# A transformer block on eight cores: last w_kv slab in two transfers, four buffers for own x tiles, state kept in front of a tile's decay

**Profiler page.** The page is one execution under the profiler, slowest core; times in us unless marked ns, Lnnn a source line. Parts: engine busy times, 40 slices in busy tenths (PEclk is TensorE's granted clock), DMA queues, the critical chain, the costliest instruction groups (busy, mean ns, idle before and its releaser), DMA issues.

```text
span 1713.1 us, 21740 instructions; the slowest of 8 cores (1692.5 to 1713.1 us)
## 1 busy us (share of the span) xinstructions
PE 1622.3 (95%) x8110; PEld 755.5 (44%) x8110; DVE 552.5 (32%) x942; ACT 345.0 (20%) x686; POOL 284.8 (17%) x251
## 2 busy tenths in 40 slices
PE   2589999999999999999999999999999999999997
PEld 2333344444444544444444444444444444444443
DVE  2356651496255522244110220110220011220047
ACT  4410570265232311133001001000001000000124
POOL 1000000000000002332000351000450000540048
PEclk9987779999999999999999999999999999999999
DMA  9999493966698796773987254533455342455433
GB/s 231 192 168 161 148 182 58 152 105 123 112 147 137 122 234 135 126 120 76 146 148 123 50 92 83 96 64 60 74 99 85 63 87 37 74 100 97 71 89 160
DMA packets 50534, 198.29 MB, mean 116 GB/s; under 512 B 2656, under 2 KB 2816, under 8 KB 46976
## 3 DMA queue, kind: packets, MB, share of 16 engines
q0 software_dynamic: 43952, 159.56, 56.5%
q1 hardware_dynamic: 6480, 37.35, 6.3%
HBM read 348.06 MB, written 8.39 MB: 208 GB/s over the span
## 4 chain that ended last, share of the span: by engine, by line
PE 81%; DMA 9%; DVE 4%; issue 2%; POOL 2%; ACT 1%; POOLq 0%; DVEq 0%; ACTq 0%; SPq 0%
PE psf L418 53%; PE psf L695 15%; PE psf L576 5%; DMA slab<-w_kv 2%; POOL xres L1362 2%; DMA slab<-w_mod 2%; DMA slab<-w_in 2%; DMA slab<-w_out 2%; PE psf L665 2%; DMA xt<-xs 1%; PE psf L427 1%; PE psf L412 1%; DVE kf L1089 1%; DVE sp_u L1074 1%; PE psf L685 1%
## 5 line engine op out<-in xcount | busy, mean ns | idle before, releaser
L418 PE MATMUL psf<-h2T,slab 128*128 128x512 bf16 x2688 | 582.0, 379 | 0.0
L418 PEld LDWEIGHTS psf<-h2T,slab 128*128 128x128 bf16 x2688 | 262.7, 98 | 319.2 <-issue 4.0
L1362 POOL TENSOR_TENSOR xres<-xres,etmp 128x512 f32<-128x512 f32 x160 | 219.3, 1375 | 231.1 <-DVE etmp L1198 221.9
L695 PE MATMUL psf<-slab,hT 128*128 128x512 bf16 x1152 | 249.1, 379 | 0.0
L418 PE MATMUL psf<-hxT,slab 128*128 128x512 bf16 x1024 | 229.1, 384 | 0.0
L1331 DVE TENSOR_TENSOR hT<-psf,sgate 128x512 bf16<-128x512 f32 x88 | 60.9, 692 | 481.3 <-PE psf L418 481.3
L933 ACT ACTIVATE sgate<-psf 128x512 bf16<-128x512 f32 x88 | 52.5, 597 | 779.9 <-PE psf L418 761.2
L1198 DVE TENSOR_TENSOR etmp<-psf,bc 128x512 f32<-128x512 f32 x160 | 110.5, 691 | 278.0 <-PE psf L695 175.9
L695 PEld LDWEIGHTS psf<-slab,hT 128*128 128x128 bf16 x1152 | 112.7, 98 | 135.9
L418 PEld LDWEIGHTS psf<-hxT,slab 128*128 128x128 bf16 x1024 | 100.1, 99 | 121.9 <-issue 16.4
L576 PE MATMUL psf<-slab,hxh 128*128 128x512 bf16 x384 | 105.3, 438 | 15.0 <-DVE hxh L1001 6.7
(11 more groups left out here) (196 smaller groups left out, 1065.6 us busy)
## 6 DMA issues: line engine op xcount, KB each, us to landing
slab<-w_mod POOLq DMA_DIRECT2D x24, 2048.0 KB, 17.9
slab<-w_ffn_gate POOLq DMA_DIRECT2D x11, 2048.0 KB, 15.7
slab<-w_ffn_up POOLq DMA_DIRECT2D x11, 2048.0 KB, 15.7
slab<-w_ffn_down POOLq DMA_DIRECT2D x12, 1536.0 KB, 12.3
xt<-xs SPq DMA_DIRECT2D x16, 1024.0 KB, 11.6
slab<-w_in POOLq DMA_DIRECT2D x6, 2048.0 KB, 28.7
slab<-w_conv POOLq DMA_DIRECT2D x8, 1536.0 KB, 23.9
xres<-xs SPq DMA_DIRECT2D x8, 1024.0 KB, 11.8
```

The costliest lines, as they stand in the source:

```text
L418: ins = pe.matmul(ps, lhsT=lhs(k), rhs=rhs(k), start=(k == 0), stop=(k == KC - 1))
L695: ins = pe.matmul(ps[:], lhsT=hT[:, c, t * 128:(t + 1) * 128], rhs=slab[:, c, :], start=(c == 0), stop=(c == nk - 1))
L1362: pool.tensor_tensor(out=x, in0=x, in1=added_in(added[0])[:], op=ALU.add).then_inc(G.sem, G.tick("res", added[0]))
```

**Old kernel.**

| | before |
|---|---|
| time, median of 3 runs | 1704.44 us |
| profiled execution: time, span | 1714.75 us, 1713.1 us (slowest core, 5) |
| spans of the eight cores | 1692.5 to 1713.1 us |
| PE busy | 1622.3 us, 95% |
| DVE busy | 552.5 us, 32% |
| ACT busy | 345.0 us, 20% |

**Computes.**

```python
cum = jnp.cumsum(log_a, axis=3)
last = cum[:, :, :, -1:, :]
q_e = q * jnp.exp(cum)
k_e = k * jnp.exp(-cum)
scores = jnp.where(tri, jnp.einsum('bhnid,bhnjd->bhnij', q_e, k_e), 0.0)
o_intra = jnp.einsum('bhnij,bhnjv->bhniv', scores, v)
ds = jnp.einsum('bhnjd,bhnjv->bhndv', k * jnp.exp(last - cum), v)
decay = jnp.exp(last[:, :, :, 0, :])
def step(s, inp):
    d, u = inp
    return d[..., None] * s + u, s
...
x_next = x + gt1 * mix                    # mix: attention and convolution through w_out
x_next = x_next + gt2 * swiglu(h2, w_ffn_gate[i], w_ffn_up[i], w_ffn_down[i])
return rmsnorm(x, final_g)
```

**Modification.** Four things change. Of the last w_kv slab, the columns of k are one transfer and those of v another, and TensorE waits for each ahead of the first matmul that reads it. The own x tiles take turns in four buffers in place of two; two of them lie in slab buffer 2, so two x loads wait for the third halo job, and the slab of k waits for the norm of the last own tile. The q slab waits for the fourth own tile in place of the sixth, and the mod slab behind it for the seventh. kf is gone: ke is turned, the state S is kept ahead of the decay of the tile that was added last, and that decay is applied where the state is copied to bf16 and in the next update.

```diff
--- before.py
+++ after.py
@@ -187,7 +187,10 @@
 
 def xt_turn(x):
 
-    return (x % 4, x // 4 + 1) if x < NH else (x % 2, x // 2 - 1)
+    if x < NH:
+        return x % 4, x // 4 + 1
+    own = x - NH
+    return (0, 1, 4, 5)[own % 4], own // 4 + (3 if own % 4 < 2 else 1)
 
 
 VI = {0: 0, 1: 1, 3: 2, 4: 3}
@@ -279,6 +282,7 @@
     hxh = palloc("hxh", [128, KC, T], BF16, 32768)
     xt = [palloc(f"xt{i}", [128, D], F32, 81920 + i * 8192) for i in range(4)]
     vtm_h = palloc("vtm_h", [128, NH, 1024], BF16, 65536)
+    xt += [alloc(f"xt{4 + i}", [128, D], F32, off=SB_BASE + (2 * KC * 512 + i * 2 * D) * 2) for i in range(2)]
     slabs.append(palloc("slab3", [128, 4 * COLS], BF16, 98304))
     ktm_h = alloc("ktm_h", [128, NH, 512], BF16, off=S_off)
     sp_h = [alloc(f"sp_h{i}", [128, 512], F32, off=bc_off + 4096 + i * 2048) for i in range(2)]
@@ -299,7 +303,6 @@
     nearer = {d: palloc(f"nearer_{d}", [128, 512], F32, R1 + 8192 + i * 2048) for i, d in enumerate("fb")}
     sp_u = [palloc(f"sp_u{i}", [128, 512], F32, R1 + i * 2048) for i in range(2)]
     ke = [palloc(f"ke{i}", [128, 4, 128], BF16, R1 + 4096 + i * 1024) for i in range(2)]
-    kf = [palloc(f"kf{i}", [128, 4, 128], BF16, R1 + 6144 + i * 1024) for i in range(2)]
     half_sT = {d: palloc(f"half_sT_{d}", [128, 4, 128], F32, R1 + 8192 + 2048 * i) for i, d in enumerate("bf")}
     cc_t = [palloc(f"cc_t{i}", [128, 512], BF16, R1 + i * 1024) for i in range(2)]
     u_t = [palloc(f"u_t{i}", [128, 512], F32, R1 + 2048 + i * 2048) for i in range(2)]
@@ -389,7 +392,8 @@
         gate_bias_in = stack.enter_context(nc.semaphore("gate_bias_in"))
         slab_in = [stack.enter_context(nc.semaphore(f"slab_in{i}")) for i in range(NSLAB + 1)]
         wga_in = {d: stack.enter_context(nc.semaphore(f"wga_in_{d}")) for d in "fb"}
-        xt_in = [stack.enter_context(nc.semaphore(f"xt_in{i}")) for i in range(4)]
+        xt_in = [stack.enter_context(nc.semaphore(f"xt_in{i}")) for i in range(6)]
+        kcols_in = stack.enter_context(nc.semaphore("kcols_in"))
         out_done = stack.enter_context(nc.semaphore("out_done"))
         block = stack.enter_context(nc.Block())
 
@@ -507,9 +511,8 @@
                     ins.then_inc(P.sem, P.tick(*key, "sc"))
                 if part == "turned":
                     pt = bank(*key, "kt")[:].bitcast(BF16)
-                    pe.wait_ge(V.sem, V.at(*key, "kf"))
                     for h in range(4):
-                        ins = pe.transpose(out=pt[:, h * 128:(h + 1) * 128], in_=kf[i % 2][:, h, :], identity=identb[:])
+                        ins = pe.transpose(out=pt[:, h * 128:(h + 1) * 128], in_=ke[i % 2][:, h, :], identity=identb[:])
                     ins.then_inc(P.sem, P.tick(*key, "kt"))
 
             def chain(t):
@@ -571,6 +574,8 @@
                     for what, at in walk(kind, n):
                         if what == "group":
                             s, j = at
+                            if n == 3 and j == NEAR[0] and s < 2:
+                                pe.wait_ge(*((kcols_in, 16) if s == 0 else landed))
                             ps = bank(kind, n, s, j)
                             for k in range(4):
                                 ins = pe.matmul(ps[:], lhsT=hxh[:, 4 * n + k, j * 128:(j + 1) * 128], rhs=slab[:, k, s * 512:(s + 1) * 512], start=(k == 0), stop=(k == 3))
@@ -588,7 +593,8 @@
                                 pe.wait_ge(A.sem, A.at("hs", 0))
                                 pe.wait_ge(V.sem, V.at("hs", 0, 1))
                         elif what == "begin":
-                            pe.wait_ge(*landed)
+                            if n < 3:
+                                pe.wait_ge(*landed)
                             pe.wait_ge(A.sem, A.at("hs", n))
                             pe.wait_ge(V.sem, V.at("hs", n, 1))
                         elif what == "low":
@@ -800,7 +806,7 @@
                     cum = sp_u[i % 2]
                     act.wait_ge(V.sem, V.at(*key, "cum"))
                     if i >= 2:
-                        act.wait_ge(V.sem, V.at("u", *UNITS[i - 2], "kf"))
+                        act.wait_ge(V.sem, V.at("u", *UNITS[i - 2], "ke"))
                     act.activation(out=E1[i % 2][:], in_=cum[:], func=AF.Exp, scale=-1.0 / 16).then_inc(A.sem, A.tick(*key, "E1"))
                     act.activation(out=E2[i % 2][:], in_=cum[:], func=AF.Exp, scale=1.0 / 16).then_inc(A.sem, A.tick(*key, "E2"))
                 if part == "turned" and (d == "f" or t > 0):
@@ -812,13 +818,19 @@
                 if t == NT - 1:
                     act.activation(out=Sprevb[:, t, :], in_=Sst["b"][:].rearrange("p h v -> p (h v)"), func=AF.Copy).then_inc(A.sem, A.tick("Sp0"))
                 act.wait_ge(V.sem, V.at("chain", t, "S"))
-                act.activation(out=Sprevb[:, t - 1, :], in_=Sst["b"][:].rearrange("p h v -> p (h v)"), func=AF.Copy).then_inc(A.sem, A.tick("chain", t, "Sp"))
+                for h in range(4):
+                    act.activation(out=Sprevb[:, t - 1, h * 256:(h + 1) * 256], in_=Sst["b"][:, h, :], func=AF.Copy,
+                                   scale=decs[:, UNITS.index((t, "b")), h:h + 1]).then_inc(A.sem, A.tick("chain", t, "Sp"))
 
             def forward_state(t):
                 if t > 0:
                     act.wait_ge(V.sem, V.at("f", t - 1, "S"))
                     act.wait_ge(P.sem, P.at("f", t - 1, "o", 1))
-                act.activation(out=Sfb[:], in_=Sst["f"][:], func=AF.Copy).then_inc(A.sem, A.tick("Sfb", t))
+                    for h in range(4):
+                        act.activation(out=Sfb[:, h, :], in_=Sst["f"][:, h, :], func=AF.Copy,
+                                       scale=decs[:, UNITS.index((t - 1, "f")), h:h + 1]).then_inc(A.sem, A.tick("Sfb", t))
+                else:
+                    act.activation(out=Sfb[:], in_=Sst["f"][:], func=AF.Copy).then_inc(A.sem, A.tick("Sfb", t))
 
             def forward(t):
                 if t > 0:
@@ -1044,7 +1056,10 @@
                 dve.tensor_copy(out=dst, in_=ps).then_inc(V.sem, V.tick(*key))
                 B.give(V, *key)
 
-            def state(key, S, dec, first, done):
+            def state(key, S, dec, done):
+
+
+
                 for half in range(2):
                     dve.wait_ge(P.sem, P.at(*key, "S", half))
                     if half == 0:
@@ -1052,8 +1067,8 @@
                     ps = B.of(*key, "S", half)
                     for hh in range(2):
                         h = half * 2 + hh
-                        if first:
-                            dve.tensor_copy(out=S[:, h, :], in_=ps[:, hh * 256:(hh + 1) * 256]).then_inc(V.sem, V.tick())
+                        if dec is None:
+                            dve.tensor_tensor(out=S[:, h, :], in0=S[:, h, :], in1=ps[:, hh * 256:(hh + 1) * 256], op=ALU.add).then_inc(V.sem, V.tick())
                         else:
                             dve.scalar_tensor_tensor(out=S[:, h, :], in0=S[:, h, :], scalar=dec[:, h:h + 1], in1=ps[:, hh * 256:(hh + 1) * 256],
                                                      op0=ALU.mult, op1=ALU.add).then_inc(V.sem, V.tick())
@@ -1084,10 +1099,6 @@
                     if i >= 2:
                         dve.wait_ge(P.sem, P.at("u", *UNITS[i - 2], "kt"))
                     dve.tensor_tensor(out=ke[i % 2][:], in0=tile_of(k_sb, t), in1=heads(E2[i % 2][:]), op=ALU.mult).then_inc(V.sem, V.tick(*key, "ke"))
-                    dve.wait_ge(V.sem, V.n)
-                    for h in range(4):
-                        dve.scalar_tensor_tensor(out=kf[i % 2][:, h, :], in0=E2[i % 2][:, h * 128:(h + 1) * 128], scalar=decs[:, i, h:h + 1],
-                                                 in1=tile_of(k_sb, t)[:, h, :], op0=ALU.mult, op1=ALU.mult).then_inc(V.sem, V.tick(*key, "kf"))
                 if part == "scores":
                     dve.wait_ge(P.sem, P.at(*key, "sc"))
                     dve.tensor_tensor(out=half_sT[d][:], in0=heads(B.of(*key, "sc")[:]), in1=TRI[d].unsqueeze(1).to_broadcast([128, 4, 128]),
@@ -1105,12 +1116,12 @@
                     dve.wait_ge(A.sem, A.at("Sp0"))
                 else:
                     dve.wait_ge(A.sem, A.at("chain", t + 1, "Sp"))
-                state(("chain", t), Sst["b"], decs[:, UNITS.index((t, "b")), :], False, ("chain", t, "S"))
+                state(("chain", t), Sst["b"], decs[:, UNITS.index((t + 1, "b")), :] if t < NT - 1 else None, ("chain", t, "S"))
 
             def forward(t):
                 if t < NT - 1:
                     dve.wait_ge(A.sem, A.at("Sfb", t))
-                    state(("f", t), Sst["f"], decs[:, UNITS.index((t, "f")), :], False, ("f", t, "S"))
+                    state(("f", t), Sst["f"], decs[:, UNITS.index((t - 1, "f")), :] if t > 0 else None, ("f", t, "S"))
                 dve.wait_ge(A.sem, A.at("f", t, "rs"))
                 if t == 0:
                     dve.wait_ge(glag_in, 16)
@@ -1351,7 +1362,19 @@
                     elif b == NSLAB:
```

(22 more changed lines are left out.)

**Outcome.** New time over old: 0.9893, so faster.

The changed kernel takes 1688.28 us (median of 4 runs, 1687.58 to 1689.56) where the kernel before takes 1704.19 us (median of 4): 15.9 us less. The medians alone make a ratio of 0.9907; the ratio on record, 0.9893 (95% interval 0.9852 to 0.9933), also counts the profiled execution of the kernel before, at 1714.75 us.

The account below looks back on a forecast made before the run. Where the change acts, TensorE was taken to bound the kernel. Fourth-pass terms were 0; in the units 5.6 + 1 = 6.6 us, so 1704.4 - 6.6 = 1697.8 us, range 1691 to 1705.

Parts of the forecast that it names:

- Own tiles already keep up with TensorE, so 0: Fourth pass over the halo with own tiles (about 173 to 240 us): own tiles keep up with TensorE; 0 us gain.
- The slab in two saves about 0 us: Start of the fourth pass: last w_kv slab already in, TensorE starts at 177.91 after VectorE's scaling of hxh; about 0 us.
- k's slab, waiting for the last tile's norm, is still in time: Fourth pass: norm over by about 234, slab in by 263, k starts near 287; 0 us.
- 5.6 us of waits for kf and 1 us for what stands behind it, 6.6 us: Units of v and g jobs (316 to 420 us): transposes' 5.6 us wait goes, plus 1 us shorter waits behind kf.
- The state copies cost 7 us off the path: Units: ScalarE copies go from one of 1056 ns to four of about 380 ns, 7 us in all, off the path.
- The strongest way to the other side: Fourth pass: earlier q load and four tiles share DMA engines, slab lands late; about 10 us TensorE wait at low clock, 1708.

**Why the forecast missed the size.**

**Main cause of the measured outcome.** Two gains of nearly 8 us each. The first is in the fourth halo pass: TensorE no longer waits 4.0 to 4.4 us for the last own tile, and the dip of its clock to 0.50 (1.2 GHz) behind that wait is gone. The second is in the units: 18.2 us of VectorE work are gone, and with them most of TensorE's waits for VectorE (6.7 us in the stretch, now 1.6). On one chip the kernel with the state part alone took 1693.3 us beside 1700.9 us for the kernel before, 7.7 us less, and the kernel with tiles and slab alone 1693.1 us, 7.8 us less. That makes 15.5; with both, on another chip, 15.9 were measured. The forecast had one of the two.

**"Own tiles already keep up with TensorE, so 0": wrong, the failing step.** It was read from the slowest core of the profiled execution, which ran at 0.81 of the clock from 187 to 241 us; its matmuls took so long that the last tile came nearly in time (0.5 us of wait). On the six cores at full clock TensorE waited 4.0 to 4.4 us for that tile and then ran at 0.50 for some 7 us (10 on core 1) near 227 us. For 2.7 us of it TensorE waited for the copy of the turned tile (hxT), as it also does in the changed kernel (2.5 us); the low-rank matmuls behind that took 5.5 us where they now take 3.6. So wait and dip cost 4.4 and 1.9 us, 6.3 us on core 0. With four buffers and the new load order alone both are gone and the time falls by 5.9 us. The traces of all eight cores were at hand, and their spans (1694 against 1713 us) said that the slowest was no example of the rest.

**Why the tile was late.** Its load was issued at 208.7 us, two us after the last of three slab loads of 2 MB, and took 12.5 us where the median was 6.4. The Trainium skill, "DMA: Bandwidth & Descriptors", section "Queues, rings and completion order", has each DMA engine take turns between the queues that have work for it, a packet at a time; by that rule a 1 MB tile beside a slab shares the engines with it, and the trace agrees (12.5 against 6.4 us). With the slab loads alone put off until the last tile was in, still on two buffers, no wait for a tile was left, and q started 4.0 us sooner than on a core at the same clock of 0.81 with the old order. That was not seen at full clock, where TensorE asks for the tiles sooner. Four buffers help by asking sooner: the eighth tile is asked for at 202 us or before, where it was 208.7. How much of the gain is due to the buffers and how much to the order of the loads was not measured apart at full clock.

**"The slab in two saves about 0 us": wrong by about 2 us.** On the core that I read, TensorE waited 3.1 us for the scaling of hxh, not for the slab. The cores at full clock waited longer, for w_kv (4.8 us on core 0; 4.8 us in a run with the slab in one), and with the slab in two only a wait of 3.3 us for hxh is left. Timed: with the tiles changed, 1695.0 us with the slab in one and 1693.1 us with it in two.

**"k's slab, waiting for the last tile's norm, is still in time": right.** TensorE shows no wait for it in the changed kernel.

**"5.6 us of waits for kf and 1 us for what stands behind it, 6.6 us": right in kind, too small, and its size in part luck.** The units took 145.3 us and now 137.2 us, 8.1 us less. I had counted TensorE's wait for kf as the main cost and the VectorE work as the small one. With the kf products put back on VectorE and read by nobody, 6.4 us of waits are there, now ahead of the scores, for ke, and the stretch is 143.4 us. So 6.2 us come from 18.2 us of VectorE work taken out of an in-order queue, and 1.9 us from TensorE's own wait for kf. Of the 6.2 us, 4.8 stand in the traces as waits; the other 1.4 stand as busy time of TensorE, and why is not shown. The dip to 0.50 near 387 us, which is gone too, has no share in it: in the kernel with tiles and slab alone one core had no such dip and took the same 145.3 us, as it waited 1.5 us more for VectorE instead. Core 5, the one that I read, has this dip too, at 405 to 409 us.

**"The state copies cost 7 us off the path": right that they are off the path, too small in cost.** They take 498 ns for a head where I took 380; the 28 copies of the backward chain make 11.9 us where the seven of before made 7.4. I had added 3.5 us for these seven. No loss from them shows in the units: ahead of these copies ScalarE still waits 10.8 us for VectorE.

**The strongest way to the other side** (tiles and slabs collide, TensorE waits 10 us): did not come. Own tiles now take 10 us to land where it was 6.4 us, so they do collide, but with four in turn each is asked for earlier than it is needed. A small part of it is there: on six of the eight cores TensorE now waits 0.6 to 1.3 us in the fourth pass for the mod slab, which waits for the seventh own tile.

**What stays open.** On cores at full clock the two profiled executions differ by 10.1 us, the timed runs by 15.9 us. Part of the rest could be stretches at 0.81 in the timed runs of before, shorter than those on cores 4 and 5 of its profiled execution (which took 1714.75 us and not 1704), but those runs left no trace. The fourth pass also began 2.9 us later in the profiled run after; on another chip the kernels with the same loads up to there began it at 174 to 179 us, so this may be of the run, and was not tested.

**What to carry to other kernels.**

Look at the spans and the clock of all cores before reading the page of the slowest: a core at a lower clock hides the waits that bound the others, since its TensorE is late itself. What a fall of the clock costs depends on what bounds the stretch. Behind the wait for the own tile TensorE was the bound, and 4.4 us of waiting cost 6.3; in the units TensorE waited for VectorE anyway, and a dip as clear in the rows cost nothing. Before adding buffers for a small load that comes late, look at which large loads were issued just ahead of it; and when a wait for one product is taken away on an in-order engine, ask whether the work itself goes, or only its name in the list of waits.

**What the runs showed of the hardware.**

- A third level of the granted clock, 0.81, held for 26 to 161 us at a time between 113 and 343 us of the profiled executions, on two, four or all eight cores: on cores 4 and 5 alone (before), on 0 and 1 alone (slab in two), on 0, 1, 4 and 5 (kf kept), on all (q slab later). Such executions of one kernel take 17 to 19 us longer (1699.3 against 1717 to 1719 us). The Trainium skill, "TensorE: Matmul & The Clock Gate", Part 1, has a peak-current limiter that takes a whole die to 13/16 (81.2%) of the clock while three or more of its cores run dense matmuls. The level agrees. In these profiled executions the "whole die" does not: cores 6 and 7 ran at 1.00 while 4 and 5 had 0.81. Nor does 0.81 stay with the load in them: it is in no core's rows after 343 us, though all cores run matmuls nearly without a break there (TensorE busy for 999.9 us of the last 1,013 on core 5 of the kernel before).
- The dip to 0.50 begins behind a wait and does not always follow one of the same length. 4.0 to 4.4 us of one wait went ahead of it near 227 us on every core at full clock of the kernel before. A row of twelve waits for kf, each of 0.9 us at most (5.6 us in all), has it near 387 us on the same six cores; core 4, with 6.3 us of the same waits, has none, nor has core 5 of the kernel with tiles and slab alone, with 6.4 us. Eleven waits for ke, 6.4 us in all, brought none on any core.
- A dip to 0.50 of some 3 us cost nothing in the units, where TensorE waits for VectorE (145.3 us with it and without). The one near 227 us, of some 7 us, cost 1.9 us, with 2.7 us of it spent waiting.
